# Table waits of the merge moved to the first routing, router weights loaded as plain rows, recurrence masks loaded as bytes

## The diff under test

The masks are cut into their 32-column strips on the host and loaded as bytes into their tile, where VectorE did that from a float32 copy; the waits for the recurrence's constants move from VectorE's and GpSimd's starts to their first uses. In the merge the router weights land in two tiles of their own, as whole rows, and GpSimd copies them into the combined tile; ScalarE no longer waits for the memsets ahead of the loads. VectorE's wait for the tables with the copy of the token table moves to the first routing (step 2 of the pipeline), and TensorE's two waits move to the first router product and the first rank product.

```diff
+    strip_of = np.arange(P)[:, None, None] // STRIP * STRIP + np.arange(STRIP)[None, None]
+    strips = np.take_along_axis(masks, np.broadcast_to(strip_of, (P, LEVELS + 1, STRIP)), 2).astype(np.uint8)
...
-            sp.dma_start(dd[:, :, :], A.c_masks.rearrange("p (l n) -> p l n", n=HW)).then_inc(s_const, 16)
+            sp.dma_start(masks[:, :, :], A.c_masks.rearrange("p (l n) -> p l n", n=STRIP)).then_inc(s_const, 16)
...
             pool.dma_start(T.tab.rearrange("(p n) c -> p (n c)", p=P), A.c_tab.rearrange("(p n) c -> p (n c)", p=P)).then_inc(s_zw, 16)
-            pool.wait_ge(s_const, RCONST)
...
             def output_gate(i):
                 pool.wait_ge(s_he, i + 1)
+                if not later(i, 1):
+                    pool.wait_ge(s_const, RCONST)
...
             dve.tensor_tensor(blocks(dl[:, :], P), bh[:, :, P - 1:P].to_broadcast([P, H, P]), bh, ALU.subtract).then_inc(s_dl, 1)
-            dve.wait_ge(s_const, RCONST)
-            staged = dd[:, :, :].rearrange("p a (l n) -> p (a l) n", n=P)
-            for q in range(P // STRIP):
-                r = slice(STRIP * q, STRIP * (q + 1))
-                dve.tensor_copy(masks[r, :, :], staged[r, :, r])
-            dve.drain()
-            dve.memset(tick[:, :], 0.0).then_inc(s_mk, 1)
             dve.wait_ge(s_eb, 1)
...
                 dve.wait_ge(s_lv, i * NL + slot + 1)
+                if slot == 0 and not later(i, 1):
+                    dve.wait_ge(s_const, RCONST)
                 dve.memset(tick[:, :], 0.0)
...
+        wr_group = tiny("o_wr_group", [P, KC, NG])
+        wr_expert = tiny("o_wr_expert", [P, KC, NE])
...
         def _(pool):
+            pool.wait_ge(s_mh, 1)
+            pool.wait_ge(s_wr, 32)
+            pool.tensor_copy(wr[:, :, 0:NG], wr_group[:, :, :])
+            pool.tensor_copy(wr[:, :, 2 * NG:], wr_expert[:, :, :]).then_inc(s_wrc, 1)
...
-            act.wait_ge(s_mh, 1)
             with nc.allow_non_contiguous_dma(reason="router"):
-                act.dma_start(wr[:, :, 0:NG], A.w_router_group[0].rearrange("(p k) n -> p k n", k=KC)).then_inc(s_wr, 16)
-                act.dma_start(wr[:, :, 2 * NG:], A.w_router_expert[0].rearrange("(p k) n -> p k n", k=KC)).then_inc(s_wr, 16)
+                act.dma_start(wr_group[:, :, :], A.w_router_group[0].rearrange("(p k) n -> p k n", k=KC)).then_inc(s_wr, 16)
+                act.dma_start(wr_expert[:, :, :], A.w_router_expert[0].rearrange("(p k) n -> p k n", k=KC)).then_inc(s_wr, 16)
...
             dve.drain().then_inc(s_mh, 1)
-            dve.wait_ge(s_in, 96)
-            for k in range(2):
-                dve.tensor_copy(pair[:, :, k, 0], tokid[:, :])
+
+            def tables():
+                dve.wait_ge(s_in, 96)
+                for k in range(2):
+                    dve.tensor_copy(pair[:, :, k, 0], tokid[:, :])
...
                     transposed(s - 2)
                     rows(s - 2)
+                    if s == 2:
+                        tables()
                     choose(s - 2)
...
                 if t >= 1:
                     pe.wait_ge(s_cu, t)
+                else:
+                    pe.wait_ge(s_in, 96)
...
                     if s == 1:
                         pe.wait_ge(s_wo[1], 16)
-                        pe.wait_ge(s_wr, 32)
-                        pe.wait_ge(s_in, 96)
...
                     pe.wait_ge(s_xc, s - 1)
+                    if s == 2:
+                        pe.wait_ge(s_wrc, 1)
```

More of the change, by code:

```diff
@@ L107, in host_constants @@
     tab[:, :, 0] = PADS + np.where((e % EPG >= 6) & (r < CAP), CAP + r % STRIP, r % CAP)
-    return {"c_group": group, "c_tab": tab.reshape(-1, 2), "c_eye": eye, "c_masks": masks.reshape(P, -1), "c_keep": keep, "c_bucket": bucket_of,
+    return {"c_group": group, "c_tab": tab.reshape(-1, 2), "c_eye": eye, "c_masks": strips.reshape(P, -1), "c_keep": keep, "c_bucket": bucket_of,
             "c_window": window, "c_before": before, "c_stream": stream_of, "c_rows": rows,
@@ L470, in recur @@
         s_const = m.sem("r_const")
-        s_mk = m.sem("r_mk")
         s_eb = m.sem("r_eb")
@@ L536, in recur @@
         heads = lambda ap: ap.rearrange("p (h n) -> p h n", h=H)
-        T.used_r = [s_const, s_mk, s_eb, s_dl, s_dle, s_qe, s_kc, s_kd, s_kt, s_kdn, s_dd, s_e, s_qk, s_lv, s_m, s_ma, s_o, s_su,
+        T.used_r = [s_const, s_eb, s_dl, s_dle, s_qe, s_kc, s_kd, s_kt, s_kdn, s_dd, s_e, s_qk, s_lv, s_m, s_ma, s_o, s_su,
                     s_s, s_sq, s_ss, s_r, s_y, s_yt, s_mx, s_out, s_zw, s_st, s_qm, s_vm, s_so, s_sn, s_sw, s_wgt, s_hg, s_he,
@@ L1724, in merge @@
         w1 = tiny("o_w1", [P, 1])
+        wr_group = tiny("o_wr_group", [P, KC, NG])
+        wr_expert = tiny("o_wr_expert", [P, KC, NE])
         s_wo = [m.sem(f"m_wo{c}") for c in range(2)]
         s_wr = m.sem("m_wr")
+        s_wrc = m.sem("m_wrc")
         s_in = m.sem("m_in")
```

## What the kernel has to compute

```python
p = rms_norm(h, w_norm) @ w_in                       # split into the inputs of both branches and the gates
o_rec, state = hgrn2_scan(q, k, v, logf, s0)         # gated linear recurrence, 4 heads of 128
att = attend(q, banded(k), banded(v), bias, valid, sinks)   # sliding window, 8 query heads, 2 key heads
y_rec = rms_norm(o_rec, out_gain) * silu(g_rec)
merged = sigmoid(ga) * (y_rec @ w_branch[:512]) + sigmoid(gb) * (att @ w_branch[512:])
h = h + merged @ w_out
x = rms_norm(h, w_norm_ffn)                          # routing: one of 4 groups, then 2 of its 8 experts
pg = softmax(x @ w_router_group + b_group);  g_val, g_idx = top_k(pg, 1)
le = (x @ w_router_expert + b_expert)[group g_idx];  e_val, e_idx = top_k(le, 2)
e_w = softmax(e_val) * g_val
h = h + sum over the 2 experts: e_w * ((silu(x @ wg[e]) * (x @ wu[e])) @ wd[e])
```

## The kernel as it stood

| what | value |
|---|---|
| time, median of 3 runs | 1792.91 us (1790.47 to 1793.58) |
| span of the profiled execution | 1795.1 us, mean granted TensorE clock 0.969 |
| TensorE matmuls busy | 1651.7 us (92%) |
| VectorE busy | 501.5 us (28%) |
| ScalarE busy | 485.9 us (27%) |
| GpSimd busy | 201.8 us (11%) |
| DMA | 313.21 MB, mean 174 GB/s |

### One profiled run, no edit

How to read it: one execution, slowest core, us unless ns; L and a number is a source line. 1 busy time by engine, 2 the same in 40 slices (tenths; PEclk the granted TensorE clock), 3 DMA queues, 4 the chain that set the end, 5 groups by cost and what they waited for, 6 DMA issues and landing times. The chain is left out here.

```text
span 1795.1 us, 26431 instructions
## 1 busy us (share of the span) xinstructions
PE 1651.7 (92%) x10427; PEld 777.6 (43%) x10427; DVE 501.5 (28%) x1168; ACT 485.9 (27%) x1146; POOL 201.8 (11%) x185
## 2 busy tenths in 40 slices
PE   7999999888889799999969999958999999999996
PEld 3545664455455355555524554432333333333331
DVE  2111300766764233333213324331211111111110
ACT  2255211465643344444201010001111111111111
POOL 0000000222222000000000000020111112111112
PEclk9999999899999899999889999978999999999998
DMA  4513100210037311010282221365999999999983
GB/s 142 165 61 106 47 0 25 91 37 29 24 103 237 97 42 47 29 58 18 102 321 82 94 82 66 150 231 192 375 366 385 405 377 393 406 400 387 408 324 74
DMA packets 84724, 313.21 MB, mean 174 GB/s; under 512 B 20280, under 2 KB 44000, under 8 KB 71024
## 3 DMA queue, kind: packets, MB, share of 16 engines
q1 hardware_dynamic: 62928, 231.44, 34.0%
q10 hardware_dynamic: 9136, 54.85, 7.5%
q0 software_dynamic: 12560, 25.52, 5.4%
HBM read 279.05 MB, written 54.20 MB: 186 GB/s over the span
## 5 line engine op out<-in xcount | busy, mean ns | idle before, releaser
L2273 PE MATMUL ps<-ed,hT 128*32 128x512 f32 x1152 | 171.0, 597 | 7.5 <-DMA fd<-w_expert_down 5.9
L2273 PE MATMUL ps<-eg,xsT 128*32 128x512 f32 x1152 | 172.7, 602 | 4.5 <-DVE hid L2220 3.2
L2273 PE MATMUL ps<-eu,xsT 128*32 128x512 f32 x1152 | 169.6, 593 | 7.0 <-DMA fu<-w_expert_up 7.0
L1540 PE MATMUL ps<-wg,xt 128*128 128x512 f32 x384 | 174.0, 600 | 0.0
L2273 PE MATMUL ps<-fg,xsT 128*32 128x512 f32 x384 | 172.3, 602 | 0.0
L2273 PE MATMUL ps<-fd,hT 128*32 128x512 f32 x384 | 170.7, 598 | 0.0
L2273 PE MATMUL ps<-fu,xsT 128*32 128x512 f32 x384 | 169.3, 594 | 0.0
L2208 DVE TENSOR_TENSOR xsT<-ps,wnT 128x512 f32<-128x512 f32 x48 | 30.9, 686 | 459.3 <-PE ps L2281 459.3
L284 PE MATMUL ps<-wbuf,wide 128*128 128x512 f32 (+1 forms) x360 | 145.1, 558 | 3.2 <-DMA wbuf<-w_in 2.7
L2015 PE MATMUL ps<-wo,mgT 128*128 128x512 f32 x288 | 127.2, 595 | 2.8 <-DVE o_lg L1923 2.8
L2171 ACT ACTIVATE ys<-ps,slots 128x512 f32<-128x512 f32 x48 | 30.4, 684 | 326.9 <-PE ps L2273 284.5
(11 more groups left out here) (343 smaller groups left out, 2206.6 us busy)
## 6 DMA issues: line engine op xcount, KB each, us to landing
eg<-w_expert_gate SPq DMA_DIRECT2D x23, 2048.0 KB, 18.5
eu<-w_expert_up SPq DMA_DIRECT2D x23, 2048.0 KB, 17.5
ed<-w_expert_down SPq DMA_DIRECT2D x23, 2048.0 KB, 17.6
fg<-w_expert_gate ACTq DMA_DIRECT2D x7, 2048.0 KB, 18.4
fu<-w_expert_up ACTq DMA_DIRECT2D x7, 2048.0 KB, 15.9
fd<-w_expert_down ACTq DMA_DIRECT2D x7, 2048.0 KB, 15.8
gt<-g_dram SPq DMA_DIRECT2D x9, 1024.0 KB, 5.7
wbuf<-w_in SPq DMA_DIRECT2D x7, 1024.0 KB, 7.4
```

What stands on the lines that cost most here:

```text
L1540: mm = pe.matmul(ps[2 + (n + j) % 2][:, :], x, wg[j][:, k, :], start=(k == 0), stop=(k == KC - 1))
L2273: last = pe.matmul(bank[c, :], rows[:, c], mine if q < 3 else other, start=start, stop=stop)
```

## Measured

The edit saved 0.93% of the run time.

The changed kernel takes 1775.05 us (median of 4 runs, 1771.7 to 1775.9) against 1791.69 us before, a ratio of 0.9907 with a 95% interval of 0.9894 to 0.9919. That is 16.6 us less, with an interval of 14.5 to 19.0 us.

The account below looks back on a forecast made before the run. TensorE's path was taken as the bound, idling at two places only for VectorE's waits for constants: 16.3 + 5.4 = 21.7 us, less about 1 us, from 1791.69 us before; likeliest 1772 us, range 1766 to 1780.

Parts of the forecast that it names:

- Main cause, the merge: Merge start: moving VectorE's table wait to the first routing removes TensorE's 16.3 us wait for the gated product.
- all 16.3 us go: Merge start: VectorE free at about 895 us, TensorE's branch product ends at 901.6 us, so the whole wait should vanish.
- about 1 us off for all that remains: Taken off the 21.7 us sum for remains of the moved waits and the two short copies, now in a loop step.
- Why the table was late: Merge start: the table stands behind router loads holding ScalarE's queue for 7.24, 5.26 and 3.30 us.
- Recurrence: Recurrence start: masks first needed at the masked copy, that wait empty, and TensorE's 5.4 us wait for the state operand goes.
- The rest shifts as a whole: Behind both places the chain shifts as a whole; the expert weight stream starts earlier too; no size of its own.
- The feared rival: Merge: first expert's 6 MB, some 14 us earlier, crowd output weights, gates, residual rows; about 1792 us; no separate chance.

## Review

### Why the prediction was right on the time and wrong on steps at the merge

- **Main cause, the merge: right in what moved, mis-sized in what it paid.** VectorE no longer waits 20.73 us for the token table ahead of the gating, and TensorE's 16.3 us wait for the gated tile is gone. The prediction credited all of it. The merge's head, from its first branch product to the branch product behind its first output product, went from 46.73 to 35.64 us, so 11.1 us were won.
- **The step that failed: "all 16.3 us go", with about 1 us off for all that remains.** At the moved waits themselves nothing remains: VectorE copies the token table at 943.0 us with no wait. But the prediction saw that the router loads held ScalarE's queue and took this for a matter of the table alone. ScalarE runs the copies of the merged tile behind the same issues. With the table out of the way, TensorE waited 5.1 us for those copies, and its next 32 matmuls took 15.87 us in place of 13.90 us. The balance: 16.3 - 5.1 - 2.0 = 9.2 us, and 1.7 us back because transposes and branch products no longer follow a long idle time (9.56 us before, 7.9 us after), which gives 11 us. With the same loads issued behind the copies, the wait fell to 0.76 us (for the output weights) and the head to 29.41 us, and the kernel took 1765.96 us. That shows the lost part.
- **The moved wait lengthened the hold.** VectorE's earlier product frees a buffer, and SyncE then loads 1.5 MB for the next tile at 890.8 us, in the middle of ScalarE's issues. Between the changed kernel and the same kernel with the table wait back, ScalarE's last issue ended 18.8 us after the merge's start against 15.0 us. TensorE was ready for the output product after 14.84 us. So about 3.8 of the 5.1 us come from the longer hold, an estimate from the two traces. That the moved wait lengthened it is shown, since the two kernels differ in nothing else; that SyncE's load is the link is argued.
- **The moved waits and the plain rows (router weights loaded as whole rows into tiles of their own) needed each other.** The merge's head took 46.73 us with neither, 45.96 us with plain rows alone, 43.70 us with moved waits alone, and 35.64 us with both. So each alone is worth 0.8 and 3.0 us, and the two together 11.1 us. Plain rows alone leave VectorE waiting 19.04 us for the table; moved waits alone leave TensorE waiting 12.1 us for ScalarE. The prediction gave the plain rows no term of their own, and my first theory after the result gave them 2 us; they are worth 8.1 us of the head once the waits are moved.
- **Why the table was late: only in part what the prediction said.** It blamed the router loads' issues ahead of the table. With plain rows and the wait back in place, the table was issued 6.9 us earlier than in the kernel before, counted from the merge's start, and was there only 1.7 us earlier. This cost the forecast nothing, since the wait had moved away.
- **Recurrence: right, and a little too small.** TensorE's 5.4 us wait for the state operand is gone, and the merge starts 6.26 us earlier. With float masks, VectorE's cut and the early waits back, the wait was 6.5 us and the kernel took 1781.45 us; from the recurrence's start to the merge's it took 585.8 us there and in the kernel before, and 579.3 us in the changed kernel. So 6.5 us were won where 5.4 us were forecast. One detail missed: VectorE still waited 0.70 us for the constants at the first masked copy, where the prediction had none. The last constant was no earlier by the smaller masks; its use came at 317.27 us against 316.87 us for the first use before.
- **The rest shifts as a whole: borne out within the spread.** 6.26 us at the merge's start and 11.09 us in its head make 17.4 us; the timed difference is 16.6 us (14.5 to 19.0). The part behind the merge's head took 853.9 us in the one profile before and 850.2 us in the one after, and between 845.7 and 852.5 us in five other profiles. Two things make up that spread. From the experts' first matmul to the end it took 580.2 us before and 573.6 us after, and over the seven profiles this follows TensorE's waits for expert weights: 12.9 us of waits before, 6.9 us after, and 4.4 us where half of the output weights went behind the router loads and the stage took 570.9 us. The rest of the merge took 273.7 us before and 276.6 us after, with the granted clock at 0.50 for some 4 us near its end after, where it was 1.00 before. Why the expert weights came late in one profile and not in another is open, and with one profile of each kernel none of it is credited to the change.
- **The feared rival, the early expert weights crowding out what TensorE needs, did not come, and its condition hardly arose.** The prediction had the first expert's loads issued some 14 us earlier. ScalarE's issues were still held, so the first came at 905.57 us against 913.90 us, and counted from the merge's start 17.35 us against 19.42 us. With the router and expert loads behind the copies it came at 17.37 us, and TensorE waited 0.76 us for the output weights. Loads issued 14 us earlier were in none of these runs.

So the time of 1775.05 us lies inside the predicted 1766 to 1780 us, 3 us above the likeliest value. The merge gave 5.2 us less than its term; that the recurrence gave about 1 us more than its own, and that 1 us was taken off for remains of the moved waits which came to nothing, brought the sum nearer, which is luck and not the mechanism.

### What to carry to other kernels

When a wait is taken away, look at what every engine's program does up to the next meeting point: an engine that issues loads ahead of its own arithmetic can be the next to come last. Issue what the stage needs first, put the engine's first arithmetic behind that, and only then the loads for later. Ask too which transfers the earlier work will release, since they run beside those that are already under way. Two parts of a change that each look nearly worthless alone may both be needed, so a part is judged with the other in place.

### What the runs showed of the hardware that was not expected

- **An issue is held by what is ahead of it in its engine's queue.** The same 16 KB router load issued in 10.91 us behind 4 MB of output weights, in 4.01 us when it was issued 6.9 us later after the merge's start, and in 0.59 us behind 2 MB. While ScalarE's issue was held, SyncE's issue at 890.76 us took 0.33 us, so the hold belonged to ScalarE's own queue. The Trainium skill, "Perfetto Trace Analysis", section DMA Instruction — HWDGE (DVE, Sync), says that the profiled span of such an issue ends when the sequencer is free for the next instruction. The trace agrees: ScalarE's copies started at 907.03 us, right behind its last issue, after 17.57 us put down to "issue".
- **The hold was longer where another queue moved more.** It ended 8.3 us after the merge's start where SyncE loaded the next tile only later (902.83 - 894.48 before, 896.29 - 888.01 with the table wait back), and 12.0 us after it where VectorE's earlier product let SyncE load 1.5 MB more at 890.8 us. At the 397 GB/s that this core moved between 890 and 900 us in the changed kernel, those 1.5 MB are about 4 us, an estimate. No run held SyncE's load back by itself, so that its traffic is the cause is argued from these times and not shown. The Trainium skill, "DMA: Bandwidth & Descriptors", section Issuing engines are not separate DMA queues, says that transfers of all issuing engines share the same DMA engines and interleave, which fits these rows. The same section of the Trainium skill says that the time the sequencer takes to start a transfer is usually small beside the transfer; that holds for the 0.33 to 0.65 us issues here, and not for the held ones.
- **A 5 us wait cost 2 us more, and the surcharge did not follow the wait's length.** The windows of the changed kernel around it (busy time of each engine, then the granted clock, the DMA share and GB/s):

```profile
904.00:908.00 4.00, 0.00 (x0) 0.00 (x0) 1.08 (x2) 0.97 (x2) 0.00 (x0) 0.64 1.04 387
908.00:912.00 4.00, 3.84 (x5) 1.78 (x6) 0.00 (x0) 0.11 (x1) 0.54 (x2) 0.51 1.09 382
912.00:916.00 4.00, 4.00 (x10) 1.75 (x10) 0.00 (x0) 0.00 (x0) 0.00 (x0) 1.00 1.06 444
```

TensorE idles from 903.06 to 908.16 us, the granted clock falls to 0.51, close to the level of 1.2 GHz, and it is back at 2.4 GHz by 912 us: 5 matmuls fit into 4 us, then 10. With the loads behind the copies the clock stayed at 1.00 and the 32 matmuls took 13.97 us. In the other runs these matmuls took 16.75 us behind a wait of 3.39 us, 15.43 us behind 5.0 us and 16.94 us behind 12.1 us.

- **The clock fell at one place in one execution and not in another.** Near the end of the merge TensorE runs the same instructions behind the same waits of 1.43 and 1.31 us in the changed kernel and in the one with the loads behind the copies, and was busy for 1.73 us of 4 us in both. In the 4 us behind that the granted clock was 0.50 and TensorE ran 11 matmuls in the changed kernel (from 1151.86 us); it was 1.00 and TensorE ran 16 in the other (from 1144.86 us). From the end of the merge's head to the experts' first matmul the first took 276.6 us and the second 272.7 us. So a few microseconds between two single profiles can be the clock's alone.
